# A mixture-of-experts kernel whose two-expert turns spread the previous turn's output behind later groups of weight units

**Trace summary.** How to read it: one execution, slowest core, us unless ns; L and a number is a source line. 1 busy time by engine, 2 the same in 40 slices (tenths; PEclk the granted TensorE clock), 3 DMA queues, 4 the chain that set the end, 5 groups by cost and what they waited for, 6 DMA issues and landing times.

```text
span 1843.2 us, 28265 instructions
## 1 busy us (share of the span) xinstructions
PE 1762.5 (96%) x11540; PEld 1305.3 (71%) x11540; DVE 848.5 (46%) x1195; ACT 691.7 (38%) x896; POOL 4.5 (0%) x6
## 2 busy tenths in 40 slices
PE   6999999999999999997999999999999999998987
PEld 3677677888887899997877877766546887653433
DVE  3434425434533656756569875554104555410111
ACT  4332622222224726534467655543003454400001
POOL 0000000000000000000000000000000000000000
PEclk9999999999999999998999999999999999999999
DMA  9835266434621331320279889999999999999996
GB/s 362 297 125 171 81 221 237 158 93 150 226 92 57 103 91 59 92 81 23 69 269 332 334 331 408 409 409 409 408 409 399 406 407 408 406 408 409 409 409 244
DMA packets 161843, 479.96 MB, mean 260 GB/s; under 512 B 14976, under 2 KB 58160, under 8 KB 155568
## 3 DMA queue, kind: packets, MB, share of 16 engines
q1 hardware_dynamic: 161712, 478.14, 68.5%
HBM read 477.03 MB, written 1.05 MB: 259 GB/s over the span
## 4 chain that ended last, share of the span: by engine, by line
PE 71%; DMA 17%; DVE 4%; ACT 3%; SPq 3%; issue 2%; DVEq 0%; ACTq 0%
PE ps L676 17%; PE ps L678 16%; PE ps L677 16%; DMA arena<-in_moe_up 5%; PE ps L1429 5%; DMA arena<-in_moe_w 4%; DMA raw<-in_moe_up 4%; DMA raw<-in_moe_w 3%; SPq L625 2%; DVE w_lo L1982 2%; PE ps L1500 2%; PE ps L695 1%; PE ps L1084 1%; PE ps L1418 1%; PE ps L1082 1%
## 5 line engine op out<-in xcount | busy, mean ns | idle before, releaser
L1982 DVE TENSOR_TENSOR w_lo<-raw,w_hi 128x1024 fp32r<-128x1024 f32 x242 | 292.6, 1221 | 317.3 <-ACT w_hi L1595 313.5
L1595 ACT ACTIVATE w_hi<-raw 128x1024 fp32r<-128x1024 f32 x242 | 253.3, 1056 | 422.0 <-PE ps L678 329.6
L676 PE MATMUL ps<-h_hi,w_hi 128*128 128x512 f32 (+1 forms) x736 | 279.2, 379 | 3.0 <-DVE h_lo L2064 2.2
L678 PE MATMUL ps<-h_lo,w_hi 128*128 128x512 f32 (+1 forms) x736 | 273.3, 371 | 0.0
L677 PE MATMUL ps<-h_hi,w_lo 128*128 128x512 f32 (+1 forms) x736 | 273.0, 371 | 0.0
L1982 DVE TENSOR_TENSOR w_lo<-arena,w_hi 128x1024 fp32r<-128x1024 f32 x144 | 174.0, 1223 | 100.3 <-ACT w_hi L1595 95.3
L1595 ACT ACTIVATE w_hi<-arena 128x1024 fp32r<-128x1024 f32 x144 | 152.4, 1060 | 126.3 <-DMA arena<-in_moe_up 65.3
L676 PEld LDWEIGHTS ps<-h_hi,w_hi 128*128 128x128 f32 x736 | 138.6, 188 | 47.4 <-issue 22.1
L678 PEld LDWEIGHTS ps<-h_lo,w_hi 128*128 128x128 f32 x736 | 138.6, 188 | 24.5
L677 PEld LDWEIGHTS ps<-h_hi,w_lo 128*128 128x128 f32 x736 | 138.8, 189 | 22.6 <-issue 0.5
L676 PE MATMUL ps<-w_hi,s_hi 128*128 128x512 f32 x336 | 134.1, 399 | 4.0 <-DVE w_lo L1982 3.3
(11 more groups left out here) (364 smaller groups left out, 2281.3 us busy)
## 6 DMA issues: line engine op xcount, KB each, us to landing
arena<-in_moe_up SPq DMA_DIRECT2D x256, 512.0 KB, 11.7
raw<-in_moe_up SPq DMA_DIRECT2D x192, 512.0 KB, 11.1
arena<-in_moe_w SPq DMA_DIRECT2D x128, 512.0 KB, 14.0
raw<-in_moe_w SPq DMA_DIRECT2D x96, 512.0 KB, 14.5
arena<-in_w_ada SPq DMA_DIRECT2D x35, 1024.0 KB, 5.0
raw<-in_ffn_w SPq DMA_DIRECT2D x66, 512.0 KB, 5.8
raw<-in_w_in_odd SPq DMA_DIRECT2D x40, 512.0 KB, 3.6
scratch<-in_w_ada SPq DMA_DIRECT2D x11, 1024.0 KB, 6.1
```

The lines of the kernel that those rows point to most:

```text
L676: pe.matmul(dst, s_h, m_h, start=start, stop=False, **kw)
L678: return pe.matmul(dst, s_h, m_l, start=False, stop=stop, **kw)
L1595: act.activation(w_hi[:, o % R, :], src, ACT.Copy).then_inc(hi_done, 1)
L1982: dve.tensor_tensor(w_lo[:, o % R, :], src, w_hi[:, o % R, :].bitcast(F32), ALU.subtract).then_inc(lo_done, 1)
```

**Timings so far.**

| | us |
|---|---|
| median of 3 runs | 1850.13 (1847.75 to 1851.99) |
| profiled execution, own time | 1844.99 |
| its span, first to last instruction | 1843.2 |
| PE busy | 1762.5 (96%) |
| DVE busy | 848.5 (46%) |
| ACT busy | 691.7 (38%) |
| weights and inputs read | 477.03 MB |

**Computes.**

```python
def moe_swiglu(h, router_w, w1, w3, w2):
    logits = (h @ router_w).astype(jnp.float32)
    top_v, top_i = lax.top_k(logits, TOP_K)
    top_p = jax.nn.softmax(top_v, axis=-1)
    comb = jnp.sum(jax.nn.one_hot(top_i, N_EXPERTS, dtype=jnp.float32) * top_p[..., None], axis=-2).astype(h.dtype)
    y = jnp.zeros_like(h)
    for e in range(N_EXPERTS):
        y = y + comb[..., e:e + 1] * swiglu(h, w1[e], w3[e], w2[e])
    return y
```

**Patch.** Three edits in the mixture of experts. The places of the spread in the two-expert turns move from 4 and 8 units to 12 and 20 on PE, and from steps 5 and 7 to steps 12 and 20 on DVE: it stands behind groups 3 and 5, just ahead of the first and second `turn_m`. Since these write bank 6, which the spread writes too, the first `turn_m` and `turn_s` wait for the first half to be added, and the second `turn_m` for the second half; the second half of the spread waits until DVE has read the first turned block. And `route_over` moves from step 30 of turn 0 to step 30 of turn 1.

```diff
-            def turn_m(m, cb, adds):
+            def turn_m(m, cb, adds, both):
                 pe.wait_ge(eu_hid, tally(m, CB, cb + 1))
-                if cb == 0:
+                if both and cb < 2:
+                    pe.wait_ge(acc_rdy, 2 * adds + cb)
+                elif cb == 0:
                     pe.wait_ge(acc_rdy, tally(adds, 2, 1))
-                else:
+                if cb:
                     pe.wait_ge(et_lo, tally(m, CB, cb))
...
-            def turn_s(s, cb, bank, adds):
+            def turn_s(s, cb, bank, adds, both):
                 pe.wait_ge(sx_hid, tally(s, CB, cb + 1))
                 if cb == 0:
-                    pe.wait_ge(acc_rdy, tally(adds, 2, 1))
+                    pe.wait_ge(acc_rdy, 2 * adds if both else tally(adds, 2, 1))
...
-            def scatter(kind, n, half, adds, last_s=None):
+            def scatter(kind, n, half, adds, last_s=None, turned=None):
                 pe.wait_ge(acc_rdy, tally(adds, 2, 1 + half))
+                if turned is not None and half:
+                    pe.wait_ge(et_lo, turned * CB + 1)
...
                 if both:
-                    places = {2: (4, 8)}[len(steps)]
+                    places = {2: (12, 20)}[len(steps)]
...
-                places = {0: (), 2: (5, 7), 4: (4, 5, 6, 7)}[len(steps)]
+                places = {0: (), 2: (12, 20) if both else (5, 7), 4: (4, 5, 6, 7)}[len(steps)]
...
-                    if tau == 0 and v == 30:
+                    if tau == 1 and v == 30:
                         route_over()
```

More of the change, by code:

```diff
@@ L1353, in old_outputs @@
                         scatter(what, prev_m if what == "m" else prev_s, half, adds if x < 2 else adds + 1,
-                                prev_s if prev_kind in ("Q", "P") and x == 0 else None)
+                                prev_s if prev_kind in ("Q", "P") and x == 0 else None, m if both else None)
                 def m_unit(v):
@@ L1442, in moe_turn @@
                             if has_m:
-                                turn_m(m, cb - 1, done)
+                                turn_m(m, cb - 1, done, both)
                             if has_s:
-                                turn_s(s, cb - 1, 5 if both else 6, done)
+                                turn_s(s, cb - 1, 5 if both else 6, done, both)
                     if cb == 2 and has_m:
@@ L1505, in moe_turn @@
                         if has_m:
-                            turn_m(m, CB - 1, done)
+                            turn_m(m, CB - 1, done, both)
                         if has_s:
-                            turn_s(s, CB - 1, 3 if both else 6, done)
+                            turn_s(s, CB - 1, 3 if both else 6, done, both)
                     if cb == 2:
```

**After the run.** About level: a run takes 0.16% more time than it did.

The changed kernel takes 1854.15 us, the median of 20 runs (1849.33 to 1856.05), beside 1850.83 for 20 runs of the kernel before (1846.01 to 1853.63): a ratio of 1.0016, 95% interval 1.0009 to 1.0023, or +3.0 us (+1.7 to +4.3). The forecast was +1.4 and 1851.5 us. The time lies inside the whole range of the prediction, but outside the 1850 to 1853 that it gave its own forecast; the difference lies inside the 0.2%.

A forecast was written before the change was run, and what follows sets the result against it. The prediction took the weight stream to bound the kernel from turn P on, PE and DVE in turn M. Its terms, -1.0 + 0.2 + 2.2 = +1.4 us, gave 1851.5 us, range 1847.0 to 1855.5.

The forecast's parts named there:

- What bounds the kernel: From turn P on the weight stream at 409 GB/s sets the time; in turn M, PE and DVE do.
- Part 1: Overflow columns leave turn M, whose idle PE goes: gain 1.0 us; cost 0 in turn P.
- rival 3: PE's clock falls in Q's idle 3.9 us, costing some 1.5 us: 1853; chance 0.05.
- Rival 4: Moved columns free nothing, as another split is late at once: +1.0 on the forecast, 1852.5; chance 0.07.
- Part 2: Later spread in turn P: PE waits 1.42 us per half; cost 0.2 us, bounds -0.5 to +1.2.
- Unit 58: Turn P, the unit for S20's slot: due at 1141.5, expected at 1141.3 to 1141.6, just in time.
- Part 3: Later spread in turn Q: dips gone, -1.15 us, but late slots cost +1.45 and +2.1; sum +2.2 us.
- unit 38: Turn Q, slot released in group 4: due at 1440.15, expected at 1441.6 with 5.3 us landing, +1.45 us.
- rival 1: Stream refills faster or runs on with few units queued; Q gains its dips: 1847.2 to 1849.0; chance 0.25.
- rival 2: Stream starves more in Q and P, at 6.6 us landing time: 1853.9 to 1855.3; chance 0.13.
- The sum: Whole kernel: -1.0 + 0.2 + 2.2 = +1.4 us, 1851.5 us after shifting by the profile's 5.1 us below the median.

The follow-up runs named there:

- e1: Kernel before with only the overflow columns moved from turn M to turn P; ratio 0.9964 to the kernel before.
- e9: Kernel before with only the overflow columns moved to turn P, measured again on another chip; ratio 0.9975.
- e6: Changed kernel with the spread behind groups 2 and 4 (8, 16) in both turns, on PE and DVE; ratio 0.9972 to the kernel before.
- e4: Changed kernel with unread matmuls on PE behind each half of Q's spread, filling its waits; ratio 0.9989 to the kernel before.
- e8: Kernel before, unchanged, profiled once more; 1852.5 us in its one profiled run.
- e7: Kernel before with two unread matmuls on PE ahead of Q's first spread; ratio 0.9989 to the kernel before.
- e2: Kernel before with the spread moved behind groups 3 and 5 only in turn Q, columns not moved; ratio 1.0019.
- e3: Kernel before with the spread moved behind groups 3 and 5 only in turn P, columns not moved; ratio 0.9987.
- e11: Changed kernel with the overflow columns back in turn M, only the spread's places changed; ratio 1.0024 to the kernel before.
- e5: Changed kernel with only DVE's adds moved to steps 9 and 17; ratio 0.9999 to the kernel before.

**Why the prediction was right and where it was wrong.**

**What bounds the kernel: right in the main.** Turn Q takes 7.6 us longer, and its stream pauses for 7.7 us more (8.9 against 1.2). What lies behind the stream varies too: from the last landing of a unit to the end it takes 17.7 us in the profile of before and up to 20.0 us in the others, whatever the edit.

**Part 1: the mechanism right, the term too small.** Turn M gained 1.17 us in place of 1.0. With the stretch behind the gather of P the stages show 2.8 of the 4.6 to 6.7 us that the runs of e1 and e9 give; where the rest comes from isn't shown. Missing in the prediction was the clock behind that gather: the earlier trace rows were read only as a price for rival 3, at 0.63, without the question whether an execution could have more of it. Of the six profiles without the moved columns five had 1.6 us more there, and the sixth is the one that the prediction rested on. Rival 4, that the columns free nothing, falls.

**Part 2: right in place and length, too small in price.** The transposes came at 1106.27 behind 1.41 us idle (worked out: 1106.1 and 1.42), and the clock stayed at 1.00. The turn lost 0.6 us in the changed kernel, and 309.5 to 310.2 us in all five kernels with the late places in P stand against 308.7 to 309.1 in those without. That is 0.6 to 1.2 in place of 0.2, inside the bounds given (e6, with the places (8, 16), has 307.8). Unit 58 was called just in time, and it was: in the changed kernel it was issued at 1135.5 and landed 4.7 us later, 1.27 us behind unit 57. What the stream lost from 1136 to 1142 shows in a later unit, 68, which landed 2.7 us behind 67; why that one isn't shown.

**Part 3: the gain right, the pauses less than half of what came, and a step missing.** The dips went (-1.4 worked out; 1.2 measured, by the sum over windows of 2 us). The late release alone costs 2.0 and 2.1 us, by e4, where the prediction had 1.45 and 2.1. That the sizes agree is in part luck, since the landing time in them is wrong. The earlier trace rows were read as loads with nothing queued ahead. But there SP issued a unit every 1.36 us and each took 5.3 to land, so that three others were still under way at each issue. A unit issued with nothing under way took 3.6 us, in the kernel before (issued at 1083.97) and in the changed one (1438.7, the very unit 38 of Q that was priced):

```profile
raw<-in_moe_up SPq DMA_DIRECT2D x1, 512.0 KB, 3.6
...
arena<-in_moe_up SPq DMA_DIRECT2D x1, 512.0 KB, 3.6
```

In e4 these two units, 38 and 54, took 3.8 and 4.4 us and landed only 0.4 and 0.7 us late. Most of the rest of the first pause lies in the units behind: 40 and 41, issued at 1437.2 and 1437.7, took 5.9 and 7.3 us and landed 1.8 and 2.0 us behind the unit ahead, where a running stream has 1.28. So rival 1 was right about the first unit's refill time and wrong that Q would then pause little; rival 2 (6.6 us and more) falls, though the measured 1854.15 lies inside its price of 1853.9 to 1855.3. The rule of the Trainium skill that the prediction set beside this term ("DMA: Bandwidth & Descriptors", Anatomy of one DMA) is given there for transfers that GpSimd issues, and these are issued by SP; its 3.2 us lie nearer to these 3.6 us than the 5.3 that was taken.

The missing step is the clock, rival 3, to which 0.05 was given at +1.5 us. It happened on top of the forecast, in the profile at both waits, and costs about 2 us of stream each time, because PE comes late to a slot that is late already. The chance rested on one row, the idle 1.57 us without a fall of the earlier trace rows. That the profile of before had no fall there was luck: e8, the same kernel, had 2.2 us of idle time at this place and a fall, and so had e1. The price was mis-sized by leaving out the second wait and by taking PE's loss from a fall behind which no wait stood: at 0.50 the first raw part lost 2.5 us and the second 1.6.

The Trainium skill ("TensorE: Matmul & The Clock Gate", HAM oscillation), which the prediction named beside rival 3, tells of a kernel whose clock is thrown back by waits for data, and in the section behind it (A second HAM failure mode) of one where short idle times between groups of matmuls do it. The trace agrees with both: 3.9 us of idle PE had a fall behind it three times of three, and 1.4 us in three of five places in Q.

**The sum: nearer than its terms.** In the profiled pair the terms missed 5.3 us. In the runs only 1.6 are left of it, because the base was off as well; that the forecast came so near is luck. The profiled execution of before lay 5.1 us under the median of three runs, and the prediction moved the result up by the same 5.1, as if the difference were the same in both kernels. It wasn't: against the medians of 20 runs the profile of before lies 5.8 us low, that of the changed kernel 2.5. What the first lacks, e8 shows, which is the same kernel and 7.5 us longer: 1.6 us behind P's gather, where its clock is low for longer, 3.9 in Q, where the clock falls, and 1.8 behind Q, where the end behind the last landing takes 19.7 us in place of 17.7. The change takes away the fall at Q's start (worth some 2 us on the mean, by e7), and with the columns moved the one behind the gather is shorter.

A sum of the parts as they were measured is no check of this account, since the parts don't add up. What the runs show is the place of the loss (e2) and that the clock is about half of the pauses (4.3 of 8.4 us, e4 beside the changed kernel) and 5 us in the runs; e6 shows that neither half comes with the spread one group earlier.

What stays open: why the gather's fall is shorter with the columns moved, what e3 gains, why the columns bring 4.4 us beside e7 and 1.5 us beside e11, why the parts don't add up, and why 1.4 us of idle PE throw the clock back in some executions of Q only.

**What to carry to other kernels.**

When a profiled execution lies well off the median, don't shift the result by the difference: compare a second execution stage by stage, and see what the first lacks, since the change may touch just that. Price a new wait of TensorE twice, at the full clock and with the next stretch at the 1.2 GHz level, above all ahead of the release of a ring's slots; if the wait can't be removed, cheap matmuls that nobody reads may pay. Better, put work that another engine must finish a whole group of matmuls ahead of the step that needs it: with the places (8, 16), one group earlier, Q's stream pauses for 0.2 us in all, and the kernel is as fast as with the columns moved alone. And before a landing time is put into a sum, see how many transfers were under way in the row that it is taken from.

**What the runs showed of the hardware.**

The granted clock fell to 0.50 behind 1.4 us of idle PE in Q three times of five (first wait of e5, second of after and e5; not the second of e2 and e11), and never behind the same 1.36 to 1.41 us in turn P, where the windows over both waits are at 1.00 in after, e3, e4, e5 and e11. Nor does the length of the idle time alone decide: in e7 PE stood idle for 2.40 us ahead of Q's first group, and no fall followed.

```profile
1395.52 0.47 PE L676 MATMUL ps<-w_hi,s_hi 128*128 128x512 f32 x1 [2.40 <-DVE w_lo L1984]
...
1395.00:1400.00 5.00, 4.48 (x20) 3.74 (x21) 4.05 (x4) 2.51 (x3) 0.00 (x0) 1.00 1.03 408
```

Behind the gather of P the clock falls with PE busy all the time, and the time to the first S matmul then comes in steps of 1.6 us: 34.49, 36.07, 37.7. The kernel before shows 36.08 in one execution and 37.7 in another (e8). Its runs of one batch differ by 7 to 11 us; that such falls make most of this is only argued.

A load of 512 KB that SP issued with nothing under way landed 3.6 us later (1059.30 and 1083.97 in the kernel before, 1438.7 in the changed one); with three others under way it took 5.3 us (rows 3).
